# Two layers of a sparse-attention encoder: index columns first, the choice of keys and the u/v projections spread over the attention's steps, the output projection tile by tile

## The chip, the core and the metric

The kernel runs on one core of a Trainium2 chip. The core has a matrix engine (TensorE, PE in the profile), which multiplies 128x128 tiles into PSUM banks; VectorE (DVE), ScalarE (ACT) and GpSimd (POOL), which work on rows of 128 partitions; and SyncE (SP), which here only issues DMAs. Each engine runs its own list of instructions in order and waits for the others on semaphores. The metric is the device time of one execution in microseconds (us), which covers both layers; less is better.

## The reference

Five row tiles of 128 rows go through two layers: tiles 0 to 3 are the 512 frames of a new stream (the prompt), tile 4 holds 16 frames each of 8 running streams (the sample), which also see 256 cached keys each. One layer is, in fp32:

```
xn = rms_norm(x)
q | k | v | q_idx | k_idx | w_idx | u | v_s | g_a | g_b = xn @ W_in
   # widths 512 | 128 | 128 | 256 | 32 | 8 | 512 | 512 | 1024 | 1024;  q, k, q_idx, k_idx are rotated
score = sum over 8 heads of w_idx * relu(q_idx . k_idx)      # for every query and admissible key
sel   = top_k(score)                 # prompt: 128 of up to 512 keys; sample: 68 of 272
a     = softmax(q . k over sel) @ v  # 8 heads of 64, 2 key heads
s     = gelu(u) * (W_s @ layer_norm(gelu(v_s)) + b_s)        # in chunks of 128 rows
h     = x + (sigmoid(g_a) * (a @ W_pa) + sigmoid(g_b) * (s @ W_pb)) @ W_out
y     = h + experts(rms_norm(h))     # top group of 4, top 2 of its 8 experts
```

The rotated keys, the values, the rotated index keys and the normalised v_s rows of the sample are outputs too. A final rms_norm ends the kernel.

## The kernel before, in words

**Weights.** The columns of a layer's weights come as 16 units of 512 columns or so (2 MB each, one DMA) through a ring of 4 slots; unit u lies in slot u mod 4. In order: QU (q), KU (k, v, and the index queries), IU (the last 40 columns: index keys and the weights of the index heads, with the cached index keys in the same slot), UU and VU (u and v_s), KCU and VCU (cached keys and values), SU (the chunk weights), then gate and projection columns GAU, GBU, PABU twice (a first and a second half of the 1024 columns), and the two output columns OUTU. SP issues the load of a unit when the unit four places earlier is done with.

**First stage, to the first probabilities.** TensorE transposes the normalised rows, then runs `proj_job` for one unit and one row tile at a time: eight matmuls of 128x128 by up to 512 columns into one of banks 4 to 7. The jobs of q, k and the index columns stand first (15), ScalarE copies each result out, and VectorE rotates all of a tile (`rotate`). Then TensorE transposes the index queries and keys. The index scores follow for four tiles in the order IDX_TILES = (3, 1, 2, 4); tile 0 needs no choice. For each of 8 heads TensorE makes a product (L738, for the sample tile four with 272 columns, L742), ScalarE applies relu, and VectorE or GpSimd adds it with its weight to the score (L348): GpSimd for tile 1, VectorE for the others. VectorE then finds the best keys eight at a time: MAX8, MATCH_REPLACE8 (L1296), 16 rounds for a prompt tile and 9 for the sample, for tile 3 ahead of the other scores and for tiles 1, 2 and 4 behind them. Beside that, TensorE runs the ten jobs of u and v (L674; HEAD_JOBS and TAIL_JOBS), whose Gelu ScalarE applies as it copies them out, and transposes q and k (L749, L754).

**Attention.** There are 40 steps, one for a row tile and a head (ATT_UNITS: 8 steps each for tiles 0 to 3, then 8 for the sample), so steps 8 to 15 are tile 1's, 16 to 23 tile 2's, 24 to 31 tile 3's. A step runs through: logits (TensorE, L796), added to the mask (VectorE, `masked_logits`, L1472), Exp with the sum (ScalarE, `exps`, L1149), reciprocal and multiplication (VectorE, `normalise`, L1483), transposes of the probabilities (TensorE, L812), copy out (ScalarE, `probs_out`, L1159), values products (TensorE, L827). TensorE is three steps ahead with the logits (LOOK = 3). At step n ScalarE does exps(n+1), then probs_out(n-1). In steps 6 to 13 TensorE also runs the eight matmuls of one gate tile (`gate_step`, L853), whose Sigmoid (L1171) ScalarE applies at step 14; it is the only early one (EARLY = 1). In steps 15 to 20 it transposes the sample's cached keys into bank 7 (`stream_keys`, KEYS_AT). Statistics of the layer norm of v_s (`ln_step`) run on VectorE in steps 0 to 9, the normalisation itself on GpSimd.

**Merge and output.** After the attention come the chunk products (L881 the transposes of their weights, L890), then the gate and branch projections (L674, L924) in units n = (column half, row tile), the transposes of the merged rows (L935), and the output projection (L674): column half 0 for all five tiles, then column half 1, in banks 4 to 7. The second norm's power function runs on GpSimd for the groups of tiles NORM2 = 0 to 2, 3, and 4. TensorE transposes the normalised rows (`norm_transposes`, L660) and makes the routing products (`route`, L955) after the projection, three tiles and then one and one. The experts come last.

**Queues of DMAs.** SP's list holds the ring's units in their order, and among them expert weights, which go to places that come free during the merge and the output projection. Ahead of the load of the second gate column SP also waits until the early gate tile has been used (`mg_done`). GpSimd's list holds the outputs of keys and values, the copies that repeat keys over partitions, the norms' power functions and the loads of the router.

## Time and profile before

| | |
|---|---|
| time, median of 3 runs | 1710.73 us (1702.65, 1710.73, 1712.46) |
| the profiled execution | 1712.53 us, its span 1711.0 us |
| granted TensorE clock, mean over the span | 0.897 |
| busy share of TensorE, VectorE, ScalarE, GpSimd | 86%, 31%, 19%, 13% |
| DMA | 210.34 MB, mean 123 GB/s |
| layer 1: first projection starts | 25.34 us |
| layer 1: first transposes of probabilities | 219.01 us |
| layer 1: attention's last transposes are over, chunk stage starts | 341.45 us |
| layer 1: output projection starts | 563.61 us |
| layer 1: last routing products end (650.81 + 3.64) | 654.45 us |
| layer 2: first projection starts | 870.39 us |

All views are of the one profiled execution. Times in the chain and the timeline count from the span's start. In the chain a row "start, us, engine line xN" is a piece of work on which the end depended. In PE's rows one matmul of fp32 shows as two records, so a job of eight matmuls shows as x16. The granted clock is a share of 2.4 GHz: 1.00 is 2.4, 0.50 is 1.2. "[idle before <- releaser]" at the end of a row of the timeline is the time that the engine stood before it and what ended that. A table load (ACT_TABLE_LOAD) is ScalarE's change from one set of functions to another; the instruction order shows where they stand.

### The profile page before, as it was taken

How to read it: one execution, taken by the hardware profiler on the slowest of the kernel's cores; microseconds unless marked ns; L12 is line 12 of the kernel's file. 1: busy time of each engine (PE TensorE's matmuls, PEld its weight loads, DVE VectorE, ACT ScalarE, POOL GpSimd, SP SyncE). 2: the span in 40 equal slices, each digit the busy share in tenths (PEclk: the TensorE clock that was granted, in tenths of full speed). 3: DMA queues.
4: the chain of work that ended last, by engine and by line, in shares of the span. 5: the costliest groups of instructions: out<-in, count | busy, mean ns of one | idle time of the engine just before them, and what ended most of it. 6: DMA issues, size and time to landing. Idle time of an engine off the chain costs nothing.

```text
span 1711.0 us, 15767 instructions
## 1 busy us (share of the span) xinstructions
PE 1467.0 (86%) x5592; PEld 786.1 (46%) x5592; DVE 536.2 (31%) x1579; ACT 331.7 (19%) x712; POOL 226.8 (13%) x353
## 2 busy tenths in 40 slices
PE   5999999999999994987289999998999999849860
PEld 3464545654344453555144644456443444635440
DVE  1048944411000116211310789454000010252114
ACT  3013145310000120221220222343000010202112
POOL 4023032000000000222120230500000000013210
PEclk9988968999999995999689799799999999869995
DMA  7120010140602233799351201004124041339965
GB/s 228 49 67 15 4 49 7 54 136 0 221 0 86 74 111 114 298 411 383 147 161 49 67 19 49 7 0 140 50 81 140 0 160 74 108 113 381 406 258 197
DMA packets 93498, 210.34 MB, mean 123 GB/s; under 512 B 26128, under 2 KB 31472, under 8 KB 93408
## 3 DMA queue, kind: packets, MB, share of 16 engines
q1 hardware_dynamic: 80480, 183.86, 30.1%
q0 software_dynamic: 12928, 25.34, 4.2%
q8 instruction: 48, 0.79, 0.2%
q14 instruction: 42, 0.34, 0.1%
HBM read 196.16 MB, written 27.74 MB: 131 GB/s over the span
## 4 chain that ended last, share of the span: by engine, by line
PE 74%; DMA 7%; DVE 6%; SPq 5%; issue 3%; ACT 3%; POOLq 1%; POOL 1%; DVEq 0%; ACTq 0%
PE bank L674 41%; PE bank L924 7%; PE bank L991 4%; PE bank L827 3%; SPq L379 3%; PE bank L796 3%; DMA ring<-in_w_in 2%; PE bank L801 2%; PE bank L1002 2%; PE bank L812 2%; PE bank L955 2%; SPq L384 2%; DVE x L1612 1%; PE bank L853 1%; DMA more<-in_w_eu 1%
## 5 line engine op out<-in xcount | busy, mean ns | idle before, releaser
L674 PE MATMUL bank<-ring,xt 128*128 128x512 f32 (+1 forms) x1728 | 719.8, 579 | 12.2 <-DMA ring<-in_w_in 8.7
L674 PEld LDWEIGHTS bank<-ring,xt 128*128 128x128 f32 x1728 | 328.7, 201 | 394.3 <-issue 391.2
L1529 DVE TENSOR_TENSOR scr<-scr,bank 128x512 f32<-128x512 f32 x18 | 12.4, 687 | 347.8 <-PE bank L924 347.8
L991 PE MATMUL bank<-ring,xt 128*64 128x256 f32 x512 | 98.5, 389 | 16.1 <-issue 16.1
L500 POOL TENSOR_SCALAR stat<-stat 128x5 f32<-128x5 f32 (+2 forms) x11 | 2.2, 198 | 704.4 <-ACT uv L1072 604.5
L1195 ACT ACTIVATE scr<-bank 128x512 f32<-128x512 f32 x38 | 20.7, 594 | 376.6 <-PE bank L674 376.6
L991 PE MATMUL bank<-qkv,xt 128*64 128x256 f32 x256 | 71.3, 441 | 4.5 <-issue 4.5
L991 PEld LDWEIGHTS bank<-ring,xt 128*64 128x64 f32 x512 | 57.8, 140 | 35.1 <-issue 19.5
L924 PE MATMUL bank<-ring,att 128*128 128x512 f32 x160 | 72.3, 595 | 0.4
L924 PE MATMUL bank<-ring,sgt 128*128 128x512 f32 x160 | 71.9, 592 | 0.0
L1589 DVE TENSOR_TENSOR xt<-bank,gain 128x512 f32<-128x512 f32 x68 | 43.8, 686 | 75.1 <-PE bank L984 75.1
L1472 DVE CUSTOM_DVE_ANT_0 scr<-bank,mb 128x128 f32<-128x128 f32 (+4 forms) x80 | 38.4, 480 | 78.7 <-PE bank L796 58.3
L660 PE MATMUL bank<-ident,scr 128*128 128x128 f32 x80 | 13.8, 345 | 56.4 <-ACT scr L1078 56.4
L796 PE MATMUL bank<-kt,sgt 64*128 64x128 f32 (+3 forms) x128 | 59.8, 565 | 1.7 <-ACT sgt L1131 1.7
L827 PE MATMUL bank<-ring,qkv 128*64 128x128 f32 x320 | 55.2, 308 | 6.8 <-ACT ring L1159 6.8
L827 PEld LDWEIGHTS bank<-ring,qkv 128*64 128x64 f32 x320 | 36.5, 149 | 53.0 <-ACT ring L1159 29.4
L1282 DVE TENSOR_TENSOR scr<-qkv,rope_t 128x320 f32<-128x320 f32 (+1 forms) x40 | 15.8, 396 | 143.2 <-ACT qkv L1100 142.9
L984 PE MATMUL bank<-ident,uv 128*128 128x128 f32 x272 | 42.6, 304 | 20.4 <-DMA uv<-xd,mb 17.2
L1296 DVE MATCH_REPLACE8 mb<-stat,mb 128x512 f32<-128x512 f32 (+3 forms) x114 | 58.9, 523 | 0.0
L1149 ACT ACTIVATE scr<-scr,stat 128x128 f32<-128x128 f32 (+4 forms) x80 | 44.1, 551 | 70.4 <-DVE stat L1475 70.3
L1596 DVE TENSOR_TENSOR xt<-xt,bank 128x128 f32<-128x128 f32 x34 | 9.8, 289 | 151.2 <-ACT xt L1217 151.2
L1296 DVE MAX8 stat<-mb 128x8 f32<-128x512 f32 (+3 forms) x114 | 56.5, 531 | 1.4
(266 smaller groups left out, 1753.6 us busy)
## 6 DMA issues: line engine op xcount, KB each, us to landing
ring<-in_w_in SPq DMA_DIRECT2D x16, 2048.0 KB, 9.9
ring<-in_w_ed SPq DMA_DIRECT2D x38, 512.0 KB, 16.3
ring<-in_w_eg SPq DMA_DIRECT2D x32, 512.0 KB, 10.1
ring<-in_w_eu SPq DMA_DIRECT2D x32, 512.0 KB, 17.1
ring<-yd SPq DMA_DIRECT2D x10, 1024.0 KB, 9.0
more<-in_w_ed SPq DMA_DIRECT2D x16, 512.0 KB, 13.9
qkv<-in_w_eg SPq DMA_DIRECT2D x16, 512.0 KB, 7.2
qkv<-in_w_eu SPq DMA_DIRECT2D x16, 512.0 KB, 12.4
```

What stands on the lines that cost most here:

```text
L379: sp.dma_start(places[i][0][:, 1024 * n:1024 * n + 1024], a[w].rearrange("l g e (p k) f -> (l g e) p (k f)", k=KD)[row]).then_inc(landed_s ...
L384: sp.dma_start(places[i][1], a["w_ed"].rearrange("l g e f d -> (l g e) f d")[row]).then_inc(landed_sem, 16)
L674: mm = pe.matmul(out, xt[:, k, t * P:(t + 1) * P], rhs[:, k, :], start=(k == 0), stop=(k == KD - 1))
L796: mm = pe.matmul(out, qt[r, j, t * P:(t + 1) * P], kt[r, 0:KEYS[t]], start=True, stop=True)
L827: mm = pe.matmul(o_b[r, j * P:(j + 1) * P], qkv[:, c, v], pt[:, c * P:(c + 1) * P], start=(c == 0), stop=(c == t))
L924: mm = pe.matmul(b[2 + half_][:, :], src[:, j, t * P:(t + 1) * P], w[:, 4 * half_ + j, :], start=(j == 0), stop=(j == 3))
L984: mm = pe.transpose(banks[k // 4][:, (k % 4) * P:(k % 4 + 1) * P], xin[q][:, k:D:KD], idm)
L991: mm = pe.matmul(banks[2 + z][BR * h:BR * h + BR, 0:2 * P].rearrange("p (m f) -> p m f", m=2), xin_t[z][:, k, BR * h:BR * h + BR], w[:, :, ...
L1149: act.activation(probs[k][:, 0:KEYS[t]], probs[k][:, 0:KEYS[t]], ACT.Exp, bias=nmx[:, k:k + 1], scale=ATT_SCALE, accum_out=den[:, k:k + 1] ...
L1296: make(*args, **kwargs).then_inc(dve_chain, 1)
L1472: then(V.tensor_tensor_reduce(out=probs[k][:, 0:KEYS[t]], in0=banks[SBANK[n % len(SBANK)]][:, 0:KEYS[t]], in1=score(t), scale=1.0, scalar= ...
L1589: V.tensor_tensor(xin_t[z][:, 4 * hf:4 * hf + 4, :], banks[hf][:, :].rearrange("p (k r) -> p k r", k=4), gain[:, bass.ds(L, 1), 1, 4 * hf: ...
```

## The change

**Columns.** The 552 columns of k, v and the index become two units of 276 (KW), KU and IU, and are loaded and projected first; QU comes third, VU fourth, UU fifth. So the slots are KU 0, IU 1, QU 2, VU 3, UU 0.

**Index stage.** VectorE rotates the index columns first (`turned_idx`), and the rows of q and k later, a tile at a time among the scores (`turn_rows`), tile 4's in step 0 of the attention. The tiles are scored in the order 1, 2, 3, 4, all of them on VectorE, with four buffers for the relus in place of two. The jobs of q stand between the index products. GpSimd scores nothing; its copies of index keys move ahead of the outputs of keys and values.

**Jobs of u and v.** DENSE_JOBS = 16: one tile of v is projected in the first stage, the other nine are spread over steps 0 to 22 of the attention (FILL: halves of four matmuls in steps 0 to 7, then 3, 3 and 2 matmuls), in bank 7. Their Gelu stands in ScalarE's step, and ScalarE's table changes for it and back, which is ten pairs of loads more in a layer.

**Choice of keys.** The rounds of a tile are spread over steps: tile 1's over steps 0 to 5, tile 2's over 6 to 13, tile 3's over 14 to 21, the sample's over 22 to 28. The statistics of the layer norm move to steps 9 to 18.

**The step.** The multiplication of the probabilities by the reciprocal moves from VectorE to ScalarE (`normalise`). ScalarE's order at step n is: exps(n+1), normalise(n), probs_out(n-1), then a Gelu or a copy of cached keys where there is one. The early gate tile goes, and with it SP's wait on `mg_done`; all ten tiles of that column are projected in the merge. The cached keys are transposed in steps 10 to 23, in banks 4 and 5.

**Output.** The output projection goes tile by tile, both column halves of one, in banks 5 to 7, and the transposes of a tile's normalised rows and its routing stand between the projections of the tiles behind it. The second norm's power function runs for one tile at a time. The slot of OUTU's first half is free after its ninth projection, not after its fifth.

The rows below are rows of the instruction order: the line in the respective version, operation, output<-inputs, tile shape, number in a row. First ScalarE, in the attention at tile 1's steps, before (L1149 is exps, L1159 probs_out):

```order
L1149 ACTIVATE scr,stat<-scr,stat 128x256
L1159 ACTIVATE ring<-bank 128x128
L1149 ACTIVATE scr,stat<-scr,stat 128x256
L1159 ACTIVATE ring<-bank 128x128
L1149 ACTIVATE scr,stat<-scr,stat 128x256
L1159 ACTIVATE ring<-bank 128x256
```

and with the change (L1161 exps, L1167 normalise, L1177 probs_out, L1112 the Gelu of a tile of u, L1149 a copy of cached keys):

```order
L1161 ACTIVATE scr,stat<-scr,stat 128x256
L1167 ACTIVATE scr<-scr,stat 128x256
L1177 ACTIVATE ring<-bank 128x256
L1112 ACT_TABLE_LOAD
L1112 ACTIVATE uv<-bank 128x512
L1147 ISA
L1149 ACTIVATE qkv<-bank 128x2x256
L1161 ACT_TABLE_LOAD
L1161 ACTIVATE scr,stat<-scr,stat 128x256
L1167 ACTIVATE scr<-scr,stat 128x256
L1177 ACTIVATE ring<-bank 128x256
```

An Exp and a copy followed each other; now a multiplication stands between them, and where a tile of u is finished, a Gelu between two table loads stands ahead of the next step's Exp. On TensorE, the end of the first stage before (L738 and L742 index products, L674 jobs of u and v, L749 and L754 transposes of k and q):

```order
L738 MATMUL bank<-att 128x256 x8
L674 MATMUL bank<-ring,xt 128x512 x24
L738 MATMUL bank<-att 128x384 x8
L742 MATMUL bank<-att,sgt 128x272 x16
L674 MATMUL bank<-ring,xt 128x512 x40
L749 MATMUL bank<-ident,qkv 128x128 x4
L754 MATMUL bank<-ident,qkv 128x128 x16
```

and with the change (L743 and L747 index products, L665 jobs of q and the first of v, L755 the transposes of the index queries of the sample, L767 and L771 those of k and q):

```order
L665 MATMUL bank<-ring,xt 128x512 x8
L743 MATMUL bank<-att 128x256 x8
L743 MATMUL bank<-att 128x384 x8
L755 MATMUL bank<-ident,more 128x128 x8
L665 MATMUL bank<-ring,xt 128x512 x8
L743 MATMUL bank<-att 128x512 x8
L665 MATMUL bank<-ring,xt 128x512 x8
L747 MATMUL bank<-att,sgt 128x272 x16
L665 MATMUL bank<-ring,xt 128x512 x8
L767 MATMUL bank<-ident,qkv 128x128 x4
L771 MATMUL bank<-ident,qkv 128x128 x16
```

Between the scores stood jobs of u and v in dozens; now single jobs of q stand there, tiles 1 and 2 are scored with no job between them, and only one job of v is left behind them. On TensorE, the end of the output projection before (L674 projections, L660 transposes of the normalised rows, L955 routing):

```order
L674 MATMUL bank<-ring,xt 128x512 x72
L660 MATMUL bank<-ident,uv 128x128 x24
L674 MATMUL bank<-ring,xt 128x512 x8
L960 ISA
L955 MATMUL bank<-kt,xt 128x36 x24
L660 MATMUL bank<-ident,uv 128x128 x8
L955 MATMUL bank<-kt,xt 128x36 x8
L660 MATMUL bank<-ident,uv 128x128 x8
L955 MATMUL bank<-kt,xt 128x36 x8
```

and with the change (L665, L651, L951 for the same):

```order
L651 MATMUL bank<-ident,uv 128x128 x8
L665 MATMUL bank<-ring,xt 128x512 x8
L951 MATMUL bank<-kt,xt 128x36 x8
L665 MATMUL bank<-ring,xt 128x512 x8
L651 MATMUL bank<-ident,uv 128x128 x8
L665 MATMUL bank<-ring,xt 128x512 x8
L951 MATMUL bank<-kt,xt 128x36 x8
L665 MATMUL bank<-ring,xt 128x512 x8
L651 MATMUL bank<-ident,uv 128x128 x8
L951 MATMUL bank<-kt,xt 128x36 x8
L651 MATMUL bank<-ident,uv 128x128 x8
L951 MATMUL bank<-kt,xt 128x36 x8
```

The transposes and the routing of a tile moved from behind all projections to between the projections of the next two tiles; the last tile's stay behind.

```diff
+KW = (QKV_W - K0) // 2
...
-(QU, KU, IU, UU, VU, KCU, VCU, SU) = range(8)
+(KU, IU, QU, VU, UU, KCU, VCU, SU) = range(8)
 GAU, GBU, PABU = (8, 11), (9, 12), (10, 13)
 OUTU = (14, 15)
-IDX_TILES = (3, 1, 2, 4)
-HEAD_JOBS = range(3 * NT, 3 * NT + 2)
-TAIL_JOBS = {1: range(3 * NT + 2, 3 * NT + 5), 3: range(3 * NT + 5, 5 * NT)}
+IDX_TILES = (1, 2, 3, 4)
+PROJ_JOBS = [(u, t) for u in (KU, IU, QU, VU, UU) for t in range(NT)]
+DENSE_JOBS = 3 * NT + 1
...
-GATES_FROM = 6
-GATE_STEPS = {GATES_FROM + (KD + 1) * t + k: (t, k) for t in range(EARLY) for k in range(KD + 1)}
-KEYS_AT = {GATES_FROM + (KD + 1) * EARLY + i: divmod(i, 3) for i in range(6)}
-assert max(KEYS_AT) < NPU - LOOK
+FILL = ([(2 * i + h, DENSE_JOBS + i, 4 * h, 4 * h + 4) for i in range(4) for h in range(2)]
+        + [(8 + 3 * i + h, DENSE_JOBS + 4 + i, 3 * h, min(3 * h + 3, KD)) for i in range(5) for h in range(3)])
+FILL_AT = {n: (job, k0, k1) for n, job, k0, k1 in FILL}
+KEYS_AT = {10: (0, 0), 12: (0, 1), 14: (0, 2), 18: (1, 0), 20: (1, 1), 23: (1, 2)}
+assert FILL[-1][1:] == (5 * NT - 1, 6, KD) and FILL[-1][0] < 23 < NPU - LOOK
+ROUNDS = {1: [3, 3, 3, 3, 2, 2], 2: [2] * 8, 3: [2] * 8, PT: [2, 2, 1, 1, 1, 1, 1]}
+ROUNDS_FROM = {1: 0, 2: 6, 3: 14, PT: 22}
+LN_FROM = 9
...
-                            sp.wait_ge(mg_done, EARLY)
...
-                key_scores(pool, 1)
-                pool.sem_inc(score_done, 1)
...
-                for t0, t1 in NORM2:
-                    power(rs[:, t0:t1], ss[:, t0:t1], 1.0 / D, sq_done, t1, rs_ready, t1 - t0)
+                for t in range(NT):
+                    power(rs[:, t:t + 1], ss[:, t:t + 1], 1.0 / D, sq_done, t + 1, rs_ready, 1)
...
+                def fill(n):
+                    job, k0, k1 = FILL_AT[n]
+                    u, t = PROJ_JOBS[job]
+                    if k0 == 0:
+                        if t == 0:
+                            wait_unit(u)
+                        pe.wait_ge(proj_free, job)
+                    rhs = unit(u).rearrange("p (k c) -> p k c", k=KD)
+                    for k in range(k0, k1):
+                        mm = pe.matmul(banks[7][:, :], xt[:, k, t * P:(t + 1) * P], rhs[:, k, :],
+                                       start=(k == 0), stop=(k == KD - 1))
+                    if k1 == KD:
+                        mm.then_inc(proj_psum, 1)
+                        if t == NT - 1:
+                            pe.drain().then_inc(unit_done, 1)
...
+                key_products(0)
+                key_products(1)
+                for j in range(2):
+                    pe.wait_ge(idx_relu, 2 * IH - 3 + j)
+                    for h in range(4):
+                        mm = pe.transpose(banks[j][:, h * P:(h + 1) * P],
+                                          qis_rep[:, 4 * j + h, :, :].rearrange("p c d -> p (c d)"), idm)
+                    mm.then_inc(kx_psum, 1)
+                proj_job(2 * NT + 2)
+                key_products(2)
+                proj_job(2 * NT + 3)
+                key_products(3)
+                proj_job(2 * NT + 4)
...
+                    if n in FILL_AT:
+                        fill(n)
+                    if n in KEYS_AT:
+                        stream_keys(*KEYS_AT[n])
...
-                    if n >= EARLY:
-                        mm = project(GAU[c], t, b[0][:, :])
+                    mm = project(GAU[c], t, b[0][:, :])
...
+                    t, c = divmod(n, 2)
                     if t == 0:
                         wait_unit(OUTU[c])
                     if c == 0:
                         pe.wait_ge(mt_done, 2 * t + 2)
-                    if n >= 4:
-                        pe.wait_ge(xo_done, n - 3)
-                    project(OUTU[c], t, banks[4 + n % 4][:, :]).then_inc(xo_psum, 1)
+                    if n >= 3:
+                        pe.wait_ge(xo_done, n - 2)
+                    mm = project(OUTU[c], t, banks[5 + n % 3][:, :])
+                    mm.then_inc(xo_psum, 1)
                     if t == NT - 1:
                         pe.drain().then_inc(unit_done, 1)
-                    if n == 2 * NT - 2:
-                        norm_transposes(1, range(*NORM2[0]))
-                def route(tiles):
-                    for t in tiles:
-                        pe.wait_ge(xt_done, 2 * NT + 2 * t + 2)
-                        for k in range(KD):
-                            mm = pe.matmul(banks[4][:, 36 * t:36 * t + 36], xt[:, k, t * P:(t + 1) * P], wr[:, k, :],
-                                           start=(k == 0), stop=(k == KD - 1))
-                    return mm
-                pe.wait_ge(xo_done, 2 * NT - 1)
-                pe.wait_ge(wr_loaded, 48 * L + 48)
-                route(range(*NORM2[0]))
-                norm_transposes(1, range(*NORM2[1]))
-                route(range(*NORM2[1]))
-                norm_transposes(1, range(*NORM2[2]))
-                route(range(*NORM2[2])).then_inc(r_psum, 1)
+                    if t >= 2 and c == 0:
+                        if t == 2:
+                            pe.wait_ge(wr_loaded, 48 * L + 48)
+                        route(t - 2)
+                    if t >= 1 and c == 1:
+                        norm_transposes(1, (t - 1,))
+                route(NT - 2)
+                norm_transposes(1, (NT - 1,))
+                route(NT - 1).then_inc(r_psum, 1)
...
+                def normalise(n):
+                    t, k = ATT_UNITS[n][0], n % PBUF
+                    act.wait_ge(rden_ready, n + 1)
+                    act.activation(probs[k][:, 0:KEYS[t]], probs[k][:, 0:KEYS[t]], ACT.Copy,
+                                   scale=rden[:, k:k + 1]).then_inc(p_ready, 1)
...
-                    if n in GATE_STEPS and GATE_STEPS[n][1] == KD:
-                        t = GATE_STEPS[n][0]
-                        act.wait_ge(early_psum, t + 1)
-                        act.activation(early_gate[t], banks[7][:, :], ACT.Sigmoid).then_inc(early_done, 1)
+                    if n + 1 < NAU:
+                        exps(n + 1)
+                    normalise(n)
+                    if n >= 1:
+                        probs_out(n - 1)
+                    if n in FILL_AT and FILL_AT[n][2] == KD:
+                        proj_out(FILL_AT[n][0])
...
+                for t in range(NT):
+                    act.wait_ge(xo_done, 2 * t + 2)
+                    squares(t, xn2[t], sq_done)
+                    act.wait_ge(rs_ready, t + 1)
+                    rows(1, t)
...
+                def turn_rows(t):
+                    dve.wait_ge(proj_free, 2 * NT + t + 1)
+                    rotate(t, 0, HEADS + KV, HD, rope_t[:, t, 0:HD])
+                    V.nop().then_inc(rope_done, 1)
+                key_scores(0)
+                key_scores(1)
...
+                turn_rows(0)
+                turn_rows(1)
+                key_scores(2)
+                turn_rows(2)
+                key_scores(3)
+                turn_rows(3)
...
+                    ins = V.reciprocal(rden[:, k:k + 1], den[:, k:k + 1])
...
-                    normalise(n)
+                    roots(n)
                     if n + 2 < NAU:
                         masked_logits(n + 2)
-                    if n < 2 * NT:
-                        ln_step(n)
+                    if n == 0:
+                        turn_rows(PT)
+                    for t in IDX_TILES:
+                        i = n - ROUNDS_FROM[t]
+                        if 0 <= i < len(ROUNDS[t]):
+                            for r in range(sum(ROUNDS[t][:i]), sum(ROUNDS[t][:i + 1])):
+                                select_round(t, r)
+                    if LN_FROM <= n < LN_FROM + 2 * NT:
+                        ln_step(n - LN_FROM)
...
+                for t in range(NT):
+                    residual(2 * t)
+                    residual(2 * t + 1)
+                    if t:
+                        rows_transposed(1, t - 1, L)
```

## Rows read from the trace of the kernel before

**Rows 1.** Page, part 4: the chain that ended last, by engine.
```profile
PE 74%; DMA 7%; DVE 6%; SPq 5%; issue 3%; ACT 3%; POOLq 1%; POOL 1%; DVEq 0%; ACTq 0%
```

**Rows 2.** Chain in order of time, index stage: start us, us, what.
```profile
25.34 34.34 PE bank L674 x80
94.77 14.60 PE bank L674 x80
143.63 23.43 PE bank L674 x48
171.32 7.53 PE bank L742 x32
```

**Rows 3.** Timeline, TensorE: start us, us, instructions, [idle before <- releaser].
```profile
131.12 1.45 PE L738 MATMUL bank<-att 32*128 32x512 f32 x8 [2.21 <-DVE sgt L1425]
...
219.01 0.33 PE L812 MATMUL bank<-ident,scr 128*128 128x128 f32 x1 [1.62 <-DVE scr L1483]
```

**Rows 4.** Stretches of 4 us: busy of each engine, granted clock (PEclk), DMA.
```profile
144.00:148.00 4.00, 4.00 (x6) 1.42 (x6) 3.79 (x10) 0.96 (x3) 3.64 (x5) 0.50 0.00 0
...
260.00:264.00 4.00, 3.21 (x12) 1.93 (x12) 1.98 (x7) 2.20 (x7) 4.00 (x5) 0.69 0.01 2
272.00:276.00 4.00, 4.00 (x16) 2.72 (x15) 1.01 (x4) 1.45 (x4) 0.00 (x0) 0.60 0.00 0
276.00:280.00 4.00, 3.09 (x18) 1.74 (x17) 1.64 (x7) 2.34 (x7) 0.00 (x0) 1.00 0.00 0
```

**Rows 5.** Chain in order of time, attention: pieces of steps, and its end.
```profile
249.81 0.58 PE bank L827 x4
250.39 0.37 PE bank L812 x2
250.75 0.62 PE bank L796 x2
...
256.02 0.84 PE bank L796 x2
...
286.04 0.48 PE bank L812 x3
...
287.57 0.80 PE bank L827 x6
...
290.70 0.59 PE bank L812 x4
...
341.45 0.67 PE bank L881 x4
```

**Rows 6.** Timeline round ScalarE's change of table in the attention.
```profile
257.95 0.60 ACT L1171 ACTIVATE ring<-bank 128x512 f32<-128x512 f32 x1 [2.84 <-PE bank L853]
258.57 1.28 ACT L1149 ACT_TABLE_LOAD   x1
259.87 0.51 ACT L1149 ACTIVATE scr<-scr,stat 128x256 f32<-128x256 f32 x1
...
260.79 0.65 PE L827 MATMUL bank<-ring,qkv 128*64 128x128 f32 x4 [1.08 <-ACT ring L1159]
```

**Rows 7.** VectorE by line and shape: busy us, mean ns, then idle.
```profile
L1296 DVE MAX8 stat<-mb 128x8 f32<-128x512 f32 x32 | 22.2, 695 | 1.2
...
L348 DVE SCALAR_TENSOR_TENSOR mb<-scr,qkv,mb 128x512 f32<-128x512 f32 x14 | 10.5, 752 | 0.5
L348 DVE SCALAR_TENSOR_TENSOR mb<-scr,qkv,mb 128x384 f32<-128x384 f32 x14 | 8.7, 619 | 0.5
```

**Rows 8.** Chain in order of time, merge and routing.
```profile
451.55 15.67 PE bank L674 x32
...
563.61 34.34 PE bank L674 x80
...
635.85 6.26 PE bank L955 x48
...
650.81 3.64 PE bank L955 x16
```

305 lines of the change are left out of this document (130 added, 175 removed).

## The prediction

> **What bounds the kernel now.** I read the chain of waits first: TensorE holds 74% of it and no other engine over 7% [rows 1]. So a change pays where it removes matmul time or an idle stretch of TensorE, and costs where it puts one in. The chain in order of time [rows 2] then gives the pace of the dense projections: 80 records of 512 columns take 34.34 us, 0.429 us each (one matmul is two records, one tile of 8 matmuls is 6.87 us). 80 records of 40 columns take 14.60 us, 0.18 us each, so narrow matmuls are nearly as dear as wide ones; 32 records of 272 columns take 7.53 us, 0.235 us each, in proportion to their columns. The timeline shows where TensorE stood still [rows 3]: 2.21 us before the first index product, and the first probabilities are transposed at 219.01 us. From the first projection at 25.34 us that is 193.7 us for the first stage of layer 1; the attention then runs to 341.45 us [rows 5], 122.4 us. Last I read the granted clock [rows 4]. It stood at 1.2 GHz (0.50) from 144 to 148 us, after a stretch of waits, and the 48 dense records from 143.63 us took 23.43 us where 2.4 GHz gives 20.6 [rows 2]. It fell again within 260 to 264 us (0.69), just after a gap of only 1.08 us that ends at 260.79 [rows 4, 6], and came back within 272 to 276 us (0.60), after some 13 us.
>
> **The change part by part, for layer 1 (layer 2 is alike).**
>
> *Columns split 276 + 276.* The key and index columns (512 + 40) become two halves. Before: 80 records of 512 and 80 of 40, 34.3 + 14.6 = 48.9 us. After: 160 records of 276 at 0.235 x 276/272 = 0.239 us, 38.2 us. A gain of 10.7 us that nothing hides, because TensorE is the bound there.
>
> *Index stage.* Five query tiles and one v tile follow: 6 x 6.87 = 41.2 us. The 37 transposes cost about 0.13 to 0.15 us each, as in 0.37 us for two and 0.59 us for four or more of them [rows 5], 5.5 us. The scores of tiles 1 and 2 now come first, all on VectorE, with TensorE waiting for the ScalarE relus that wait for it. A weighted sum is 0.752 us at 512 columns and 0.619 at 384 [rows 7], so about 0.49 at 256, an estimate along that line. TensorE gets past both tiles after the ninth sum or so: 8 x 0.52 + 3 x 0.65, with 1.4 us for the first products, as the eight of 1.45 us now [rows 3], and the small transposes, about 8 us. Between zero (all covered, which no row shows) and 12 us (every sum waited for) I take 8. Tile 3 costs 4.3 us (four relus after its first product), the sample tile 7.5 us as now [rows 2]. VectorE has some 33 us of work from the first score to the last turned row, TensorE some 37 beside it, so the turned rows are in time. The 8 us wait lowers the clock as at 132 us; that costs 2.5 us. Then come the first logits (1.1 us) and, as the first v tile has just ended, the same Gelu, table load, Exp and normalise as below (3.1 us): 4.2 us to the first transposes. Sum with 0.5 us of issue: 112 us. The stage ends 81.7 us earlier, but 61.8 us of that (nine tiles of u and v) are only moved.
>
> *Attention.* TensorE's own work at 2.4 GHz: a step of tile 1 takes 0.58 + 0.37 + 0.62 = 1.57 us, one of tile 2 0.48 + 0.84 + 0.80 = 2.12 us, and steps 24 to 39 take 341.45 - 290.70 = 50.75 us [rows 5]; tile 0's step I put at 0.85 us. With eight steps each and 3 us of cached-key transposes that is 6.8 + 12.6 + 17.0 + 50.75 + 3 = 90.2 us, and the nine tiles add 61.8: 152 us.
>
> The waits are what decides. Each finished tile of u or v is a Gelu on ScalarE, and the order of instructions shows a table load before it and another before the next Exp. The first is hidden under the matmuls. The second is not: ScalarE now also normalises, and step n+1's transposes wait for that. From the end of the tile: Gelu 0.62, table 1.30, Exp 0.50 [rows 6], start to start, a normalise of 0.3 to 0.5, about 2.8 us, against 0.3 to 0.8 us of values products that TensorE still has. So TensorE stands for 2.4 us, nine times: 21.6 us. Before, the same load cost 1.08 us once [rows 6], since VectorE normalised. The copies of cached keys, in ScalarE's order ahead of the next normalise, cost 1 us at five steps, less 0.6 hidden: 4.4 us. VectorE's selection is not a bound: two rounds of tile 3, a search of 0.695 us [rows 7] and a replacement that I put at as much each, are some 3.0 us with the small operations in a step of TensorE of 2.12 + 2.29 + 0.8 = 5.2 us with its share of waits.
>
> The clock: gaps of 1.08 and 2.21 us were each followed by the lower level [rows 3, 4, 6], so I let each of the nine stalls and the entry bring it. In dense work it cost 2.8 us at 143.63 and 15.67 - 13.73 (32 records of 0.429) = 1.9 us at 451.55 [rows 2, 8]; I take 2.4, ten times 24 us. Bounds: nothing, and 6.8 us each if it stays down as long as after 261 us, 13.7 us at half speed.
>
> Attention: 152 + 21.6 + 4.4 + 24 = 202 us, 79.6 more than now.
>
> By the Trainium skill, "ScalarE: Activation LUTs", What ACT_TABLE_LOAD costs, a switch is 1283 ns of load and about 1380 ns of drain, and activations should be batched by set, which speaks against this change. By it each of the nine stalls would be an estimated 1.38 us longer, the sum 25 us higher (rival C). The trace agrees on the load and shows no drain: it starts at 258.57, where the Sigmoid of 0.60 us had begun at 257.95 [rows 6].
>
> *Merge.* The one gate tile that ran early in the attention returns: 16 records, +6.9 us. The wait for the second gate column is unchanged, as its slot is freed at the same place.
>
> *Output projection by tiles.* Now 68.7 us of projections, then routing to 650.81 + 3.64 = 654.45 us [rows 8]: 90.8 us from 563.61 [rows 8]. After: 68.7, three pairs of transposes 2.7, three routings at 6.26/3 = 2.1 us, and a tail of two transposes and two routings at the lower clock, about 11 us (the last norm, some 4 us, lies beside the first half): 89.2 us, -1.6. In SP's queue the loads of experts 6 and 7 wait for the first output column's slot, which now comes free four tiles later (28 us and the routing between them); what is queued behind them, expert 8 and the rows written for the gathers, waits for the last projections in either order. The experts are needed only after routing, so I cost this at nothing; without that cover it would be the landing of two experts, some 10 us.
>
> On GpSimd the scoring of tile 1 goes, its copies of index keys come ahead of the key and value outputs, and its norm comes one tile at a time: all beside dense matmuls, nothing on the path.
>
> **Sum.** -81.7 + 79.6 + 6.9 - 1.6 = +3.2 us a layer, +6.4 us in both, on the profiled 1712.5 us: 1719. The median is 1.8 us lower, so **1717 us**.
>
> **Rivals.**
>
> *A, the clock holds.* If gaps of 2.4 us do not lower it, ten times 2.4 and the 2.5 of the index stage go, while 1.7 us return at step 1, where VectorE still turns the last rows: 24.8 us a layer, 1717 - 50 = 1667. For it: from 276 to 280 us TensorE was busy for 3.09 of 4 us and the clock held [rows 4]. Against it: the 1.08 us gap [rows 6]. The skill's "TensorE: Matmul & The Clock Gate", HAM oscillation, says that only idle gaps longer than any of these stalls drop the clock; that is this rival, and the trace does not bear it out.
>
> *B, the clock stays down between stalls.* The steps' light work between dense pieces keeps it at 1.2 GHz for the 13.7 us that it stayed there after 261 us [rows 4]: 6.8 us a stall in place of 2.4, nine times, 40 us a layer: 1796. It decides once the pieces of two or three matmuls no longer bring the clock back before the next Gelu. Against it: pieces here are 2 to 4 matmuls dense, at 261 us there were none.
>
> *C, a second wait at each table switch.* If ScalarE has to empty before each reload and that takes as long again as the load, 1.28 us [rows 6], nine stalls in two layers are 23 us longer: 1740. Against it: the row of the load starts 0.02 us after the row before it ends. It is the page's drain, below its figure by 0.1 us a switch.
>
> **Chances.** A measurement of this kernel tells 1% (17 us) from no change. Forecast 0.52 with its own range 1697 to 1737; A 0.17; B 0.16; C 0.07; 0.08 for waits that I do not see, both ways. Faster: A, with 0.11 of the forecast's and the rest's lower tail, 0.28. Slower: B, C and 0.10, 0.33. Same: 0.39. The range reaches half way to A and most of the way to B: 1675 to 1770, with about 0.1 outside on either side.
>
> **What would show it.** Right: about 160 projection records near 0.24 us at the start; first transposes of probabilities near 137 us; ScalarE table loads between Gelu and Exp at nine steps, each followed by 2 to 3 us of idle TensorE; an attention of about 200 us with the clock dropping after stalls; routing ending 10 to 12 us after the last projection. Wrong: stalls under 1 us, or a clock at one level for the whole of the filled steps (A at the upper, B at the lower), VectorE releasing most transposes, or first transposes later than 145 us.

## The result, and the profile after

The changed kernel takes 1726.71 us (median of 6 runs, 1723.52 to 1730.65). The ratio to the kernel before is 1.0089, with a 95% interval of 1.0058 to 1.0121: 0.9% slower. The forecast was 1717 us, no change within 1%, with a range of 1675 to 1770 us. The profiled execution has a span of 1725.1 us, 14.1 more than before; 7.4 of it is in layer 1, whose end (the first projection of layer 2) moved from 870.39 to 877.78 us. Two large changes stand behind this small one.

The chain of waits by engine, to be laid beside [rows 1]:

```profile
PE 74%; DMA 7%; ACT 5%; DVE 5%; issue 4%; SPq 2%; POOLq 1%; POOL 0%; DVEq 0%; ACTq 0%
```

TensorE's share is the same; ScalarE's has gone from 3% to 5% and VectorE's from 6% to 5%. The chain in order of time (start us, us, what), first stage, answers [rows 2]:

```profile
25.92 18.60 PE bank L665 x80
44.78 18.85 PE bank L665 x80
...
89.07 8.43 PE bank L665 x16
...
101.83 8.76 PE bank L665 x16
110.59 7.33 PE bank L747 x32
117.93 6.87 PE bank L665 x16
```

The two units of 276 columns take 37.5 us where 512 and 40 took 48.9. The timeline of TensorE (start us, us, instructions, idle before and what ended it) shows the first transposes of probabilities, and those of steps 1, 2, 4, 6 and 17:

```profile
137.47 0.33 PE L834 MATMUL bank<-ident,scr 128*128 128x128 f32 x1 [2.53 <-ACT scr L1167]
...
143.47 0.33 PE L834 MATMUL bank<-ident,scr 128*128 128x128 f32 x1 [1.63 <-ACT scr L1167]
...
150.63 0.47 PE L834 MATMUL bank<-ident,scr 128*128 128x128 f32 x1 [2.42 <-ACT scr L1167]
...
165.48 0.33 PE L834 MATMUL bank<-ident,scr 128*128 128x128 f32 x1 [2.42 <-ACT scr L1167]
...
179.21 0.33 PE L834 MATMUL bank<-ident,scr 128*128 128x128 f32 x1 [2.42 <-ACT scr L1167]
...
250.31 0.55 PE L834 MATMUL bank<-ident,scr 128*128 128x128 f32 x3 [2.63 <-ACT scr L1167]
```

So the first stage takes 137.47 - 25.92 = 111.6 us, 82.1 less than before. Then a wait of some 2.4 us comes back each time a tile of v or u is finished. ScalarE's timeline round the first such wait shows why:

```profile
147.89 0.60 ACT L1112 ACTIVATE uv<-bank 128x512 f32<-128x512 f32 x1 [3.00 <-PE bank L694]
148.50 1.28 ACT L1161 ACT_TABLE_LOAD   x1
149.79 0.40 ACT L1161 ACTIVATE scr<-scr,stat 128x128 f32<-128x128 f32 x1
...
150.19 0.39 ACT L1167 ACTIVATE scr<-scr,stat 128x128 f32<-128x128 f32 x1
```

The multiplication L1167, for which TensorE's transposes at 150.63 us wait, is that of step 2; ahead of it on ScalarE stand the Gelu L1112, the load and the Exp of step 3. The waits of TensorE in layer 1's attention, the two largest rows (engine line, released by: us in total, times, longest us):

```profile
PE bank L834 <- ACT scr L1167: 31.9, 18, 2.6
PE bank L823 <- DVE sgt L1474: 1.8, 2, 0.9
```

Nine of the 18, one behind each tile, are between 2.35 and 2.63 us, 22.0 us together; four of about 1 us belong to the copies of cached keys; one, of 2.53 us, is the entry to the attention, at 137.47 us. The granted clock goes the same way. To be laid beside [rows 4], in stretches of 4 us (busy of PE, PEld, DVE, ACT, POOL, then the clock), the last row the whole attention:

```profile
148.00:152.00 4.00, 1.58 (x6) 0.92 (x5) 1.70 (x7) 3.95 (x11) 0.00 (x0) 0.77 0.01 4
152.00:156.00 4.00, 4.00 (x5) 1.60 (x6) 3.04 (x13) 0.88 (x1) 0.00 (x0) 0.50 0.00 0
156.00:160.00 4.00, 4.00 (x12) 1.69 (x11) 0.83 (x5) 0.00 (x0) 0.00 (x0) 0.88 0.00 0
...
252.00:256.00 4.00, 4.00 (x16) 1.99 (x15) 3.51 (x11) 0.58 (x2) 0.19 (x1) 1.00 0.00 0
...
137.47:346.73 209.26, 176.23 (x625) 89.34 (x625) 114.82 (x364) 88.91 (x195) 31.35 (x30) 0.89 0.09 27
```

Behind the wait at 150.63 us the clock is at 1.2 GHz and comes back within 156 to 160 us. Behind the longest wait, at 250.31 us, it stays at 2.4 GHz. Over the attention it averages 0.89, from which I estimate that some 46 of 209 us were at half speed. The end of the output projection, in the chain, answers [rows 8]:

```profile
645.45 6.95 PE bank L665 x16
...
654.72 1.98 PE bank L951 x16
...
658.63 3.59 PE bank L951 x16
```

Layer 1 by stages, from the starts of such rows, in us:

| stage | before | after | difference | forecast |
|---|---|---|---|---|
| first projection to first transposes | 193.7 | 111.6 | -82.1 | -81.7 |
| attention | 122.4 | 209.3 | +86.8 | +79.6 |
| chunk stage and merge | 222.2 | 228.6 | +6.5 | +6.9 |
| output projection to end of routing | 90.8 | 86.9 | -4.0 | -1.6 |
| the rest, with the start of layer 2 | 215.9 | 215.6 | -0.4 | 0 |

### The profile page after: what moved, and what is told of

Read it like the earlier page. It is cut to its first block, busy times and chain, and to the rows that moved or that the text cites. A ratio compares the mean times of both kernels' runs of the same rounds, so it can differ in the third digit from the quotient of the medians.

```text
span 1725.1 us, 15795 instructions
## 1 busy us (share of the span) xinstructions
PE 1440.2 (83%) x5592; PEld 777.9 (45%) x5592; DVE 531.8 (31%) x1515; ACT 403.2 (23%) x824; POOL 201.8 (12%) x331
## 4 chain that ended last, share of the span: by engine, by line
PE 74%; DMA 7%; ACT 5%; DVE 5%; issue 4%; SPq 2%; POOLq 1%; POOL 0%; DVEq 0%; ACTq 0%
PE bank L665 33%; PE bank L694 9%; PE bank L935 7%; PE bank L1001 6%; PE bank L818 3%; DMA more<-in_w_eu 2%; PE bank L1012 2%; PE bank L834 2%; PE bank L851 2%; PE bank L823 2%; DMA ring<-in_w_in 2%; ACT L1161 1%; DVE x L1628 1%; PE bank L994 1%; PE bank L743 1%
## 5 line engine op out<-in xcount | busy, mean ns | idle before, releaser
L665 PE MATMUL bank<-ring,xt 128*128 128x512 f32 (+1 forms) x1472 | 586.2, 556 | 10.1 <-DMA ring<-in_w_in 7.7
L665 PEld LDWEIGHTS bank<-ring,xt 128*128 128x128 f32 x1472 | 280.3, 192 | 294.5 <-issue 279.2
L694 PE MATMUL bank<-ring,xt 128*128 128x512 f32 x288 | 161.6, 706 | 0.0
L694 PEld LDWEIGHTS bank<-ring,xt 128*128 128x128 f32 x288 | 60.0, 222 | 82.1 <-issue 81.1
L834 PE MATMUL bank<-ident,scr 128*128 128x128 f32 x208 | 43.3, 313 | 63.7 <-ACT scr L1167 62.2
L1316 DVE MAX8 stat<-mb 128x8 f32<-128x256 f32 (+3 forms) x114 | 61.3, 538 | 2.2
L651 PE MATMUL bank<-ident,scr 128*128 128x128 f32 x80 | 14.2, 351 | 57.0 <-ACT scr L1088 57.0
L834 PEld LDWEIGHTS bank<-ident,scr 128*128 128x128 f32 x208 | 24.6, 150 | 81.1 <-ACT scr L1167 71.4
L1316 DVE MATCH_REPLACE8 mb<-stat,mb 128x256 f32<-128x256 f32 (+3 forms) x114 | 59.7, 524 | 0.0
L1555 DVE TENSOR_TENSOR x<-x,bank 128x512 f32<-128x512 f32 x20 | 13.8, 688 | 143.9 <-PE bank L665 143.9
```

The lines of the kernel that those rows point to most:

```text
L665: mm = pe.matmul(out, xt[:, k, t * P:(t + 1) * P], rhs[:, k, :], start=(k == 0), stop=(k == KD - 1))
L694: mm = pe.matmul(banks[7][:, :], xt[:, k, t * P:(t + 1) * P], rhs[:, k, :], start=(k == 0), stop=(k == KD - 1))
L834: mm = pe.transpose(banks[2 + n % 2][:, i * P:(i + 1) * P], probs[n % PBUF][:, c * P:(c + 1) * P], idm)
L1316: make(*args, **kwargs).then_inc(dve_chain, 1)
```

## The experiments

All are edits of the changed kernel, but for the last, which edits the kernel before. A row of PE's waits reads: engine and line, released by: us in total, times, longest us. A row of a stretch gives the busy time of PE, PEld, DVE, ACT and POOL and then the granted clock, the DMA share and GB/s.

**Without the table loads.**

```diff
-                        ins = act.activation(uv[:, (UU, VU).index(u), t, :], b[:, :], ACT.Gelu_apprx_tanh)
+                        ins = act.activation(uv[:, (UU, VU).index(u), t, :], b[:, :], ACT.Gelu_apprx_tanh if n < DENSE_JOBS else ACT.Copy)
```

> The nine projected tiles of u and v in the attention leave PSUM with a plain copy; their Gelu is left out, so that no table load stands in the attention's steps. Everything else is the changed kernel (1726.7 us; in it TensorE stands 2.4 us before the next step's transposes at each of the nine tiles, 31.9 us in all in layer 1's attention, and its clock is at 1.2 GHz in some 46 us of the attention). Theory T (the loads behind each Gelu make the stalls, and stalls of 2.4 us bring the clock down): each stall falls to about 1.0 us, as at the copies of cached keys, which are the same without a load; 9 x 1.4 = 12.6 us a layer, and with stalls of 1 us the clock stays up, some 20 us a layer more: 1660 us. Theory U (stalls by the loads, but the clock falls because the steps are light, whatever the stalls): 12.6 us a layer alone, 1701 us. Theory V (VectorE's rounds of selection are the bound, the loads lie in their shade): within 10 us of 1727.

Measured: 1679.45 us, 0.9804 of before (0.9780 to 0.9827). TensorE's waits and the clock in layer 1's attention:

```profile
PE bank L834 <- ACT scr L1167: 22.5, 19, 2.7
...
138.40:318.80 180.40, 156.80 (x624) 81.11 (x624) 116.07 (x364) 64.66 (x177) 31.36 (x30) 0.98 0.10 32
```

The waits fell by 9.4 us, and TensorE's busy time by 19.4 for the same matmuls, since the clock stood at 0.98. So the larger part of what the loads cost is the clock behind the stalls, as theory T has it, not U; V falls as an account of the stalls. T's 1660 us was too low: the two layers gave 47 us where it had 67. Two things in layer 1 took part of it back. The nine stalls fell to between 0.92 and 1.20 us, but a new wait of 2.75 us stands at step 22 (at 257.07 us), and there alone the clock fell in the attention (0.57 from 256 to 260 us). That wait is not a table's: the multiplication waited for a reciprocal behind a VectorE instruction (L1316, 128x512), which took 8.40 us here while GpSimd was busy, 6.97 us in the changed kernel, and 0.43 us on average in the kernel before. And behind the routing stands a gather of rows for the experts of 8.79 us that the changed kernel does not have in layer 1.

**The multiplication back on VectorE.**

```diff
...
-                    act.activation(probs[k][:, 0:KEYS[t]], probs[k][:, 0:KEYS[t]], ACT.Copy,
-                                   scale=rden[:, k:k + 1]).then_inc(p_ready, 1)
...
-                    ins = V.reciprocal(rden[:, k:k + 1], den[:, k:k + 1])
+                    then(V.reciprocal(rden[:, k:k + 1], den[:, k:k + 1]))
+                    ins = V.tensor_scalar(p, p, rden[:, k:k + 1], None, ALU.mult)
...
-                    roots(n)
+                    normalise(n)
```

> One part undone: VectorE multiplies the probabilities by the reciprocal again (40 steps, about 0.4 us each), the Gelus and both table loads stay. Theory T: the stall is not the load by itself but that step n+1's multiplication stands behind it on ScalarE; with it on VectorE the next step's transposes need only an Exp that was done ahead of the Gelu, and copies behind the load are needed only after the next piece of filled matmuls, 2.6 to 3.6 us later. So the nine stalls go, 21.6 us a layer, and the clock's 20 with them: about 1645 us. Theory T2 (the load stalls TensorE wherever the multiplication is, as one of 1.08 us was left at the gate tile before): 9 x 1.3 = 12 us a layer and half the clock, 1680 us. Theory V (VectorE has no room: some 131 us of work in the attention, and its rounds stand ahead of each multiplication): no gain, 1720 to 1740 us, with transposes released by VectorE.

Measured: 1634.83 us, 0.9544 of before (0.9523 to 0.9565). The waits of TensorE in the attention, and its stretch:

```profile
PE bank L834 <- DVE scr L1486: 4.4, 2, 2.4
...
136.60:296.90 160.30, 152.88 (x624) 80.29 (x625) 123.52 (x406) 71.29 (x156) 32.02 (x30) 1.00 0.11 36
```

All 18 table loads are still there, and no wait of the nine is left (the two of 4.4 us are the entry and step 1): T, not T2. What cost time was not the load by itself but the multiplication that stood behind it in ScalarE's order. V falls: VectorE had room for the 9 us more (123.5 busy of 160). The clock was at 2.4 GHz for the whole attention.

**One step ahead.**

```diff
-                    if n + 1 < NAU:
-                        exps(n + 1)
-                    normalise(n)
-                    if n >= 1:
-                        probs_out(n - 1)
+                    if n + 2 < NAU:
+                        exps(n + 2)
+                    if n + 1 < NAU:
+                        normalise(n + 1)
+                    probs_out(n)
...
-                    roots(n)
-                    if n + 2 < NAU:
-                        masked_logits(n + 2)
+                    if n + 1 < NAU:
+                        roots(n + 1)
+                    if n + 3 < NAU:
+                        masked_logits(n + 3)
```

> ScalarE keeps the multiplication, but Exp, multiplication and copy-out of the probabilities run one step earlier against the Gelu (order at step n: exps(n+2), normalise(n+1), probs_out(n), Gelu), VectorE's masked logits and reciprocals likewise, and its rounds of tiles 2, 3 and 4 start one step earlier, tile 1's rounds 4, 3, 3, 3, 3. Loads, Gelus and matmuls are the same in number. Theory T: whatever TensorE needs in step n+1 is done before the Gelu of step n, so the nine stalls and the five of the key copies go (about 26 us a layer), and the low clock with them (20): about 1635 us. Theory U (the clock falls anyway): 1675 us. Theory V (VectorE or ScalarE too full): within 15 us of 1727.

Measured: 1635.43 us, 0.9556 of before (0.9527 to 0.9585). This is T's number, and U and V fall. Here the multiplication stays on ScalarE, and the waits are gone as well (the longest that is left is the entry):

```profile
PE bank L834 <- ACT scr L1167: 3.8, 3, 2.5
...
137.20:297.70 160.50, 154.35 (x625) 81.29 (x625) 107.79 (x363) 90.72 (x195) 31.47 (x30) 0.99 0.11 36
```

Two edits that share nothing but taking the next step's multiplication out from behind the Gelu give the same attention, 160.3 and 160.5 us, and both beat the kernel before by some 4.5% and the changed one by 5.3%.

**Matmuls in the stalls.**

```diff
+                    if n in FILL_AT and FILL_AT[n][2] == KD:
+                        pe.wait_ge(p_raw, n + 2)
+                        for i in range(2):
+                            pe.matmul(banks[SBANK[(n + 4) % 3]][:, :], xt[:, i, 0:P], xt[:, i, 0:BLK], start=True, stop=True)
```

> The changed kernel with two matmuls of 128x128 by 512 more (1.72 us at 2.4 GHz) behind the last piece of each filled tile, into the bank of logits that is free then; their results are overwritten unused. They lie within the wait of 2.4 us, so that the time of the steps is the same and TensorE idles 0.7 us in place of 2.4 there. It measures what the stalls cost by the clock alone. Theory T: the clock stays at 2.4 GHz through the filled steps, some 20 us a layer are won, 1687 us. Theory U (the low clock does not come from these stalls): 1727 us, or some us more where the added matmuls reach beyond the wait.

Measured: 1700.04 us, 0.9910 of before (0.9878 to 0.9941).

```profile
PE bank L834 <- ACT scr L1171: 14.7, 18, 2.5
...
135.20:331.60 196.40, 180.51 (x660) 91.09 (x660) 114.80 (x364) 88.85 (x195) 31.36 (x30) 0.95 0.10 29
```

TensorE did 36 records more (15.4 us of work at 2.4 GHz), about as much as the waits fell (from 31.9 to 14.7 us), and the attention is 12.9 us shorter: the clock is 0.95. ScalarE's delay is left as it was, so most of the gain is the clock's by itself, and U falls. T had 20 us a layer. The clock still fell in three places: at the entry, which was not filled (0.57 from 136 to 140 us), from 264 to 272 us, and behind the last filled tile (0.51 from 276 to 286 us).

**All of u and v ahead of the steps.**

```diff
-DENSE_JOBS = 3 * NT + 1
+DENSE_JOBS = 5 * NT
...
+FILL = ()
...
+                turn_rows(PT)
+                for t in IDX_TILES:
+                    for r in range(sum(ROUNDS[t])):
+                        select_round(t, r)
```

> The spreading undone, the rest of the change kept (index columns first, 276 + 276, scores on VectorE, multiplication on ScalarE, output by tiles): all ten tiles of u and v are projected before the attention (nine tiles, 61.8 us, return to the first stage), and VectorE makes all its rounds of selection beside them, some 61 us, before the first masked logits. No table load and no filled matmuls stand in the steps. Theory W (the nine tiles need not be spread: TensorE is bound by its own work either way, and the spreading only brought the stalls): first stage 111.5 + 61.8 + 2 = 175 us, attention some 95 us of work, 8 of waits and 7 of clock, 110 us: 285 us a layer for 320.8 in the changed kernel, 1655 us. Theory X (without filled matmuls the steps wait for ScalarE, which now multiplies as well: tile 0's and tile 1's steps need about 1.3 to 1.8 us of it each against 0.85 to 1.6 of TensorE, and the clock stays low there): attention 140 us, 1715 us.

Measured: 1711.62 us, 0.9978 of before (0.9944 to 1.0012): X in its number, but of its two reasons only the low clock. The first stage ends at 200.27 us as W has it, and then the attention takes 132.9 us:

```profile
PE bank L834 <- ACT scr L1168: 6.4, 9, 2.4
...
201.00:290.00 89.00, 85.38 (x233) 44.60 (x233) 23.47 (x114) 40.23 (x116) 24.65 (x18) 0.50 0.13 43
```

TensorE hardly waits for ScalarE; it is busy for 85 of 89 us, at half the clock throughout. With nothing but the steps' transposes, small products and logits, it stayed at 1.2 GHz. It came back at about 290 us, in the steps of tile 3, with such work still.

**Matmuls at the entry of that kernel.** The edit is one of the kernel of the run just told:

```diff
+                for i in range(2):
+                    pe.matmul(banks[3][:, :], xt[:, i, 0:P], xt[:, i, 0:BLK], start=True, stop=True)
                 for n in range(NAU):
                     probs_transposes(n)
```

> The kernel of the run with all of u and v ahead of the steps, and two matmuls of 128x128 by 512 more (1.72 us) ahead of the first transposes of probabilities, where TensorE stood 2.36 us; their results are overwritten unused. In that run the clock fell to 1.2 GHz right behind that wait and stayed there for 88.7 us, until the sample's steps, with TensorE busy for 85 of 89 us. Theory H (the wait brings the clock down, and the light steps then cannot bring it back): with the wait filled the clock stays up until a later wait; at best 85 / 2 = 42 us a layer, 1630 us, and half of that where the waits of 0.6 us in tile 1's and tile 2's steps bring it down: 1670 us. Theory L (light steps fall to 1.2 GHz by themselves, whatever stands ahead of them): 1705 to 1715 us.

Measured: 1673.61, 1689.86, 1701.81 and 1708.06 us. The times spread too widely for one number: three lie below all ten of the kernel without the added matmuls (1702.39 to 1716.91 us), one among them, the lowest near H's 1670 us and none near its 1630. In layer 1 of the profiled run, of 1689.86 us:

```profile
190.00:200.00 10.00, 8.54 (x29) 3.79 (x27) 8.05 (x39) 4.79 (x16) 0.00 (x0) 1.00 0.40 116
200.00:220.00 20.00, 19.74 (x56) 10.17 (x56) 6.91 (x38) 9.64 (x36) 0.00 (x0) 0.53 0.13 48
220.00:240.00 20.00, 18.25 (x51) 9.12 (x50) 5.78 (x26) 9.64 (x31) 0.00 (x0) 0.50 0.00 0
240.00:260.00 20.00, 18.44 (x67) 10.09 (x68) 5.30 (x23) 9.57 (x25) 13.48 (x9) 0.69 0.00 1
260.00:280.00 20.00, 18.62 (x97) 10.47 (x95) 7.18 (x32) 14.00 (x32) 11.20 (x10) 1.00 0.37 119
```

The wait at the entry shrank from 2.36 to 0.45 us, and the clock still fell, at the start of the light steps; so H falls in its first half, and L holds for the fall. But the clock came back at some point between 240 and 260 us, with the same kind of work before and after, where it had stayed down until 290 us, and that L does not have. In layer 2 of the same trace it came back only in the steps of tile 3, as in layer 1 without the matmuls. What lets it come back, and so where the time was won, is not settled here.

**The output projection by columns.** The edit puts the order, the groups NORM2 and the banks of the kernel before back, on all four engines:

```diff
-                    t, c = divmod(n, 2)
+                    c, t = divmod(n, NT)
...
-                    if t >= 2 and c == 0:
-                        route(t - 2)
-                    if t >= 1 and c == 1:
-                        norm_transposes(1, (t - 1,))
+                    if n == 2 * NT - 2:
+                        norm_transposes(1, range(*NORM2[0]))
```

> One part undone: the output projection goes column half by column half again, with the transposes and the routing of tiles 0 to 2 behind it and the second norm's powers in three groups; the rest is the changed kernel. By the two traces from the projection's start to the routing's end there are 90.8 us in the old order and 86.9 in the new one, a gain of 4.0 us a layer where the forecast had 1.6. Theory T: 4.0 us a layer come back, 1735 us. Rival R (the loads of experts that come four tiles later in the new order cost most of it again, in the experts' stage): 1725 to 1728 us.

Measured: 1744.21 us (1734.01 to 1751.31), 1.0163 of before (1.0115 to 1.0210). The chain of its output stage:

```profile
580.28 34.34 PE bank L666 x80
...
667.45 3.64 PE bank L967 x16
```

That is 90.8 us again, 3.9 more than in the changed kernel, as T has it. What follows the routing in layer 1 takes 215.3 us for 215.6, so R falls. T's total does not hold: the median is 17.5 us up, not 8. The rest lies mostly in the attention, whose code is the same: 215.0 us for 209.3 in layer 1, with the same waits (32.0 us for 31.9). The difference is the clock behind the last stall:

```profile
288.00:316.00 28.00, 27.21 (x82) 15.77 (x82) 10.18 (x41) 14.25 (x30) 0.00 (x0) 0.51 0.34 122
```

It is 0.51 over 28 us here. In the changed kernel the low stretch ends at 304 us:

```profile
288.00:304.00 16.00, 15.19 (x44) 8.23 (x44) 5.34 (x21) 9.09 (x21) 0.00 (x0) 0.57 0.70 239
304.00:346.73 42.73, 38.60 (x246) 27.47 (x245) 20.28 (x75) 19.49 (x49) 2.96 (x4) 1.00 0.03 5
```

The last of the nine stalls has no filled matmuls behind it, and there the low clock lasts longer, by a time that differs between the two traces. Why it differs was not tried.

**The split alone, on the kernel before.**

```diff
+KW = (QKV_W - K0) // 2
...
-                    if u in (QU, KU):
-                        cols(u, u * BLK)
+                    if u == QU:
+                        cols(u, 0)
+                    elif u == KU:
+                        cols(u, K0, KW)
                     elif u == IU:
-                        cols(u, KI0, QKV_W - KI0)
+                        cols(u, K0 + KW, KW)
...
```

> The kernel before with one part of the change alone: the key and index columns in two units of 276 columns in place of 512 and 40; all else, order of jobs and engines too, as before. Theory T (narrow matmuls cost their floor, wide ones their columns): 80 records of 512 and 80 of 40 took 48.9 us, 160 of 276 took 37.5 in the changed kernel, so 11.4 us a layer: 1712 - 23 = 1689 us. Rival R (VectorE's rotation of a tile, which starts with its last columns, sets the start of the index products, and the gain is waited away): 1705 to 1712 us.

Measured: 1686.02 us, 0.9806 of before (0.9749 to 0.9864). T holds in its number, and R falls:

```profile
59.57 18.84 PE bank L677 x80
78.67 18.85 PE bank L677 x80
```

The two units take 37.7 us for 48.9 [rows 2], and nothing behind them waits it away; the median fell by 27.6 us, some more than the 23 expected.

T's reason, a floor under narrow matmuls, holds only in part. In the kernel before the narrow unit runs from 94.77 to 109.37 us, and in the middle of it the clock fell, with TensorE busy all the time:

```profile
96.00:100.00 4.00, 4.00 (x29) 4.00 (x28) 2.76 (x7) 0.41 (x2) 0.00 (x0) 0.71 0.90 192
100.00:104.00 4.00, 4.00 (x20) 4.00 (x21) 3.90 (x13) 0.20 (x1) 1.95 (x4) 0.50 0.40 102
```

The first 21 records, at 1.00, took 2.23 us, 0.11 us each, and the last 21, at 0.50, 4.68 us, 0.22 us each. From the first I estimate 8.5 us for the 80 at 2.4 GHz, in place of 14.60; so about half of the gain, 6 us, is the clock, which was at 1.00 over both units of 276. The two jobs behind them gained from it too, 13.97 us here for the 16.08 us that they took from 110.52 us on in the kernel before. This one edit, of a dozen lines, is worth more than the whole change as it stands.

## Why the prediction was right, and where it was off

**The first stage** came as forecast in sum: 111.6 us against 112. Single terms were off by about 1 us both ways: the clock cost some 3.5 us at two jobs of q (8.43 and 8.76 us for 6.87) where the forecast had 2.5, and the entry took 3.2 us for 4.2. The split gave 11.4 us where the forecast had 10.7, but its reason was half wrong: 0.18 us a record of 40 columns is not what narrow matmuls cost as such, but the mean of 0.11 us at 2.4 GHz and 0.22 us at 1.2. The sum came out because it starts from the unit's measured total, and because the units of 276 columns ran at 2.4 GHz, which the forecast took for granted.

**The stalls** are the ones described: nine of 2.35 to 2.63 us (forecast 2.4), released by the multiplication on ScalarE behind Gelu, load and Exp. With four of 1 us at the cached keys and one of 1.63 at step 1 they are 27.7 us; against the 7.4 us that TensorE waits in the attention with the multiplication on VectorE, all its waits (209.26 - 176.23 = 33.0) are 25.6 more. The forecast had 21.6 + 4.4 = 26.0. Three experiments show the cause: the waits shrink without the load, and vanish with all loads in place once the multiplication does not stand behind them, in two ways.

**The clock** cost 176.2 - 152.9 = 23.3 us of busy time against the run at full clock, for 24 forecast. The mechanism, read from two places of the old trace, held for most stalls and not for all, and that the number came so close is luck. The forecast had ten falls of 2.4 us each, one at every stall and one at the entry. In layer 1 the clock did not fall behind the entry's 2.53 us, nor behind the longest stall, the 2.63 us at 250.31; it cost 6.8 us behind the last stall (some 13.7 us at 1.2 GHz, by the 0.57 from 288 to 304 us) and 1.7 to 3.4 us behind each of the other seven. In layer 2, with stalls as long, it fell behind the entry and behind five of the nine. In the run with matmuls in the stalls, the same 2.53 us at the entry did bring it down. Why one wait does and another does not was not tried. Rival A needed the clock to hold, and fell, since it fell behind 13 of the 18 stalls. The page that rival A drew on, the Trainium skill's "TensorE: Matmul & The Clock Gate", HAM oscillation, has only longer gaps lower the clock; here most waits of 2.35 to 2.63 us were followed by the lower level. Rival B fell too: pieces of three and four dense matmuls brought the clock back within 10 us, so that 0.89 of the clock was granted over the attention; B would have had it low through the filled steps. B's mechanism is real where no filled matmuls follow, behind the last stall and in the run with u and v ahead of the steps. Rival C fell: the load started 0.01 us behind the Gelu's end, and the stalls had no second wait.

**The term that was mis-sized** is the first one of the attention, TensorE's own work with its unavoidable waits, 152 us. Without stalls and at full clock it took 160.3. Of the 8.3 us, 4.6 come from cutting the nine tiles into 23 pieces. In the run with the multiplication on VectorE, the chain has for pieces of four, three and two matmuls:

```profile
143.71 3.63 PE bank L694 x8
...
177.50 2.77 PE bank L694 x6
...
186.28 1.91 PE bank L694 x4
```

That is 0.20 us a piece over 0.429 us a record; the forecast took the tiles as if in one run. The rest is mostly waits, 7.4 us where the last 16 steps of the old kernel had 50.75 - 46.58 = 4.2. With stalls and clock 0.4 and 0.7 us below their terms this makes the 7.2 us by which the attention exceeded the forecast.

**The output projection** gave 4.0 us for 1.6. Of this 0.5 us is a slip: the forecast's terms (68.7, 2.7, three times 2.1, and 11) add up to 88.7 us, not to the 89.2 that it went on with. Three pairs of transposes took 0.9 us each as counted, but two of the three routing products took 1.7 for 2.1, and the tail behind the last projection (652.40 to 662.22 us) 9.8 for 11. **The merge** was right. The experts' loads, costed at nothing, cost nothing: the stage behind the routing is as long as before.

By stages, then, the forecast of +3.2 us for layer 1 became +6.8: +7.2 in the attention, -2.4 at the output projection, and -1.2 in the other three together. Over both layers the profiled spans differ by 14.1 us, for 6.4 forecast.

What the forecast did not say is what the spreading is for. Without it the kernel took 1711.6 us, against the 1635 us of the two step orders with spreading and without stalls: in the attention without filled matmuls TensorE ran at half the clock for 89 us of 133. The dense pieces between the steps keep the clock up. By the 85.4 us busy at 0.50 I estimate that this is worth some 42 us a layer, and the two times differ by 38 us a layer; the stalls behind the Gelus, 25.6 us of waits and 23.3 of clock, gave back more than that.

## What to carry to other kernels

Where an engine changes tables in a loop, look at what stands behind the load in its order, and whether the bound engine needs it within the next step: moved one step ahead, the attention's 18 loads a layer left none of the nine stalls. A stall of the matrix engine is to be priced with the clock behind it, which here came to nearly as much again in sum (23.3 us beside 25.6 in layer 1), though not behind every stall, and to more where only light work follows. A time per matmul is to be read beside the granted clock of its stretch: a row's mean can mix two levels, as 0.11 and 0.22 us did in the 0.18. And a projection of 512 and 40 columns is cheaper as two of 276.

## What the runs showed of the hardware

TensorE stayed at 1.2 GHz for 89 us while it was busy for 85 of them, with transposes, small products and logits alone; busy time by itself did not bring the clock back. Nor does it take a wait to bring it down: in the kernel before it fell from 1.00 to 0.50 in the middle of 80 records of 40 columns, in stretches with 4.00 us busy of 4. With pieces of two to four dense 512-column matmuls between the same steps and no stalls it was at 0.99 to 1.00 over 160 us. But dense pieces are not the only thing that lets it come back: it did so without them at about 290 us in the one run, between 240 and 260 us in the other, and what decides that is open.

Among dense pieces, waits of 2.35 to 2.63 us were followed by the lower level behind eight of nine stalls in layer 1 and five of nine in layer 2 of the changed kernel.
